# Two more short-lived places in SBUF for streamed weight units, and a new rule for choosing a place

## The diff under test

The diff adds a place, `spare7`, which lies in the 8 KB below `spare5`. To keep it clear of other tensors, `o_rs` moves from behind `o_sq` into the window of tensors that are dead by then, and `spare6` starts one such tensor lower. The lists get 24 places in place of 23. Places 22 and 23 can be filled from the end of the recurrence's history product (half 98, unit 49) and take no unit from 64 on. Where two places come free at the same half, the one that has to be given up first is now taken; before, it was the one with the lower number.

```diff
 FIRST_FREE = [0] * RING + [LAST["IV", 3] + 1] * 2 + [LAST["XR", 0] + 1] * 2 + [LAST["F", HEADS - 1] + 1] * 4
-FIRST_FREE += [HIST_AT[1] + 3] * 2 + [HIST_AT[1] + 1] * 2 + [LAST["IV", 2] + 1, LAST["XA", 0] + 1, HIST_AT[1] + 1]
-LAST_HELD = [HALVES] * (RING + PAIRS) + [LAST["U", 0]] * 2 + [HALVES] * 2 + [LAST["U", 14], LAST["U", 6], FIRST["O", 0]]
+FIRST_FREE += [HIST_AT[1] + 3] * 2 + [HIST_AT[1] + 1] * 2 + [LAST["IV", 2] + 1, LAST["XA", 0] + 1] + [HIST_AT[1] + 1] * 2
+LAST_HELD = [HALVES] * (RING + PAIRS) + [LAST["U", 0]] * 2 + [HALVES] * 2 + [LAST["U", 14], LAST["U", 6]] + [FIRST["O", 0]] * 2
@@ place_units
-        i = min((at, i) for i, at in enumerate(free_after) if LAST_HELD[i] > 2 * u)[1]
+        i = min((at, LAST_HELD[i], i) for i, at in enumerate(free_after) if LAST_HELD[i] > 2 * u)[2]
@@ build
+        cursor[0] -= 4 * GH * T
+        o_rs = put("o_rs", [P, GH * T])
...
-        o_rs = put("o_rs", [P, GH * T])
...
-        cursor[0] = after_spare + 3 * 4 * GH * T
+        cursor[0] = after_spare + 2 * 4 * GH * T
         spare.append(put_unit("spare6"))
+        assert cursor[0] <= xs_end - 3 * 4 * UW
+        cursor[0] = xs_end - 3 * 4 * UW
+        spare.append(put_unit("spare7"))
@@ SyncE's program, the wait ahead of a load
-                elif slot_of[u] == RING + PAIRS + 6:
+                elif slot_of[u] >= RING + PAIRS + 6:
                     sp.wait_ge(hist_done, 2)
```

## The program it belongs to

```python
a = rmsnorm(h, norm_mix)
hq, hf, hi, hg, aq, ak, av = split(a @ w_in)       # 2048 x 7168: recurrence (q, f, i, g), attention (q, k, v)
y_hg = hgrn2_mixer(hq, hf, hi, hg, lb, hg_norm)    # gated linear recurrence; hi are its values
y_att = chunk_attention(aq, ak, av, rel_bias)
h = h + concat([y_hg, y_att]) @ w_out              # 2048 x 2048
u = rmsnorm(h) @ w_up                              # 2048 x 11264
uc = conv_b + sum(conv_w[j] * shifted(u, j) for j in range(3))
h = h + (silu(uc[:, :5632]) * uc[:, 5632:]) @ w_down   # 5632 x 2048
h = h + sigmoid(rmsnorm(h) @ w_ple_gate) * (p @ w_ple_proj)
return rmsnorm(h, final_norm)
```

## The kernel as it stood

| | |
|---|---|
| time, median of 3 | 924.72 us (920.93 to 925.99) |
| profiled execution | 926.78 us |
| its span, slowest core | 925.0 us (cores 911.5 to 925.0) |
| TensorE busy | 873.5 us (94%) |
| VectorE busy | 664.2 us (72%) |
| ScalarE busy | 564.9 us (61%) |
| HBM read | 248.16 MB, mean 269 GB/s read and written |
| chain that ended last | PE 67%, DMA 13%, DVE 10%, ACT 3% |

### Its profile

One profiled execution on the slowest core, in us unless ns is written; L12 is line 12 of the kernel. 1 busy time (PEld: TensorE's weight loads), 2 busy tenths in 40 slices (PEclk: granted clock), 3 DMA queues, 4 the chain that ended last, 5 costly groups with the idle time before them and its releaser, 6 DMA issues.

```text
span 925.0 us, 12028 instructions; the slowest of 8 cores (911.5 to 925.0 us)
## 1 busy us (share of the span) xinstructions
PE 873.5 (94%) x4634; PEld 628.6 (68%) x4634; DVE 664.2 (72%) x798; ACT 564.9 (61%) x766; POOL 105.9 (11%) x83
## 2 busy tenths in 40 slices
PE   8997999999999999999999999999999979987785
PEld 6855788877899999999565555555555545444442
DVE  4884444467964433222899999999999989998785
ACT  5873444435322113213687988888888877876775
POOL 0000000001000000000000323333333350000011
PEclk9997999999999999999999999999999998999998
DMA  8999667512246448655999999999999999999992
GB/s 253 329 290 334 226 226 263 193 46 91 91 135 230 134 157 282 223 208 183 332 342 346 340 333 344 348 332 336 346 344 339 332 345 344 340 339 342 344 346 79
DMA packets 38179, 249.47 MB, mean 270 GB/s; under 512 B 4710, under 2 KB 5862, under 8 KB 9062
## 3 DMA queue, kind: packets, MB, share of 16 engines
q1 hardware_dynamic: 37453, 246.85, 78.0%
q10 hardware_dynamic: 669, 1.85, 0.9%
HBM read 248.16 MB, written 0.52 MB: 269 GB/s over the span
## 4 chain that ended last, share of the span: by engine, by line
PE 67%; DMA 13%; DVE 10%; ACT 3%; SPq 2%; issue 2%; POOL 1%; ACTq 0%; POOLq 0%; DVEq 0%
DMA ring<-in_weights 10%; PE bank L1627 10%; PE bank L1629 10%; PE bank L1628 10%; DVE ring_lo L1082 8%; PE bank L1616 6%; PE bank L1591 3%; PE bank L1592 3%; PE bank L1594 3%; DMA ident<-in_eye 3%; PE bank L1492 3%; PE bank L1494 3%; PE bank L1493 3%; PE bank L1541 2%; ACT w_hi L759 2%
## 5 line engine op out<-in xcount | busy, mean ns | idle before, releaser
L1082 DVE TENSOR_TENSOR ring_lo<-ring,w_hi 128x1024 fp32r<-128x1024 f32 x356 | 435.7, 1267 | 89.9 <-ACT w_hi L759 89.2
L759 ACT ACTIVATE w_hi<-ring 128x1024 fp32r<-128x1024 f32 x356 | 364.2, 1056 | 98.2 <-PE bank L1629 41.2
L1627 PE MATMUL bank<-w_hi,n_hi 128*66 128x512 f32 x352 | 139.4, 396 | 0.6 <-DVE n_lo L1321 0.3
L1628 PE MATMUL bank<-w_hi,n_lo 128*66 128x512 f32 x352 | 138.3, 393 | 0.0
L1629 PE MATMUL bank<-ring_lo,n_hi 128*66 128x512 f32 x292 | 114.8, 393 | 0.0
L1642 PE MATMUL bank<-w_hi,f_both 128*128 128x512 f32 x172 | 78.4, 456 | 18.0 <-DVE ring_lo L1082 12.1
L726 POOL TENSOR_TENSOR tap<-tap,tap 128x256 f32<-128x256 f32 x22 | 44.3, 2014 | 374.8 <-DVE tap L1331 373.9
L832 ACT ACTIVATE mixed<-bank,gain 128x264 f32<-128x264 f32 x32 | 15.4, 482 | 115.5 <-PE bank L1594 115.5
L1165 DVE TENSOR_SCALAR mixed<-bank,gain 128x264 f32<-128x264 f32 x32 | 15.8, 492 | 86.8 <-PE bank L1594 86.8
L1642 PEld LDWEIGHTS bank<-w_hi,f_both 128*128 128x128 f32 x172 | 33.9, 197 | 60.7 <-DVE ring_lo L1082 41.0
L1627 PEld LDWEIGHTS bank<-w_hi,n_hi 128*66 128x66 f32 x352 | 48.0, 136 | 35.0 <-DVE ring_lo L1082 4.7
(11 more groups left out here) (249 smaller groups left out, 1533.3 us busy)
## 6 DMA issues: line engine op xcount, KB each, us to landing
ring<-in_weights SPq DMA_DIRECT2D x191, 1024.0 KB, 23.4
spare<-in_weights SPq DMA_DIRECT2D x27, 1024.0 KB, 20.7
ring<-in_x_rows SPq DMA_DIRECT2D x8, 1024.0 KB, 4.8
xs<-in_x SPq DMA_DIRECT2D x6, 512.0 KB, 13.7
ring<-in_weights SPq DMA_DIRECT2D x5, 512.0 KB, 15.3
ring<-in_weights SPq DMA_DIRECT2D x5, 256.0 KB, 10.4
bias<-in_bias SPq DMA_DIRECT2D x1, 1056.0 KB
h<-in_x_own ACTq DMA_DIRECT2D x1, 528.0 KB
```

The lines of the kernel that those rows point to most:

```text
L759: nc.scalar.activation(high_part(n), raw(n), ACT.Copy).then_inc(hi_ready, 1)
L1082: nc.vector.tensor_tensor(low_part(n), raw(n), high_part(n).bitcast(F32), ALU.subtract).then_inc(lo_ready, 1)
L1627: nc.tensor.matmul(out, x_hi[:, kt, t0:t1], hi, start=kt == 0, stop=False)
L1628: nc.tensor.matmul(out, x_lo[:, kt, t0:t1], hi, start=False, stop=False)
```

## Forecast, written ahead of the run

It took the weight stream to bound the kernel from about 430 us to the end of the weights: 924.7 - 6.2 = 918.5 us, put at 919 for small losses, range 915 to 923.5 us.

## Timing with the edit

Faster: a run takes 0.72% less time than it did.

The median is 918.5 us against 924.72 us. The ratio of the changed kernel to the kernel before is 0.9928, with a 95% interval of 0.9914 to 0.9943: 6.7 us less, by the interval between 5.3 and 8.0 us (924.72 times one less the ratio). The prediction said 919, by the sum 918.5. The profiled execution took 919.41 us; its slowest core is now core 3, with a span of 917.6 us, and the others lie between 909.2 and 915.7 us.

A forecast was written before the change was run, and what follows sets the result against it.

The forecast's parts named there:

- the sum: Whole kernel: 924.7 us less 6.2 us, for two weight units of 1.049 MB at 341 GB/s, gives 918.5 us.
- The lead: Weight loads up to unit 81 run two units ahead, 6.2 us of transfer moved into the gap at 380 to 420 us.
- the strongest rival: Where the queue refills, DMA engines idle about two units; time stays 924.5 us or reaches 926; within 0.5% 0.29, slower 0.03.
- what is left of the shortest time: Loads from issue to landing: 15.0 us less 6.2 leaves 8.8 us, above one unit's 3.1 us, so engines should not run dry.
- TensorE's own 200 us: From 500 to 750 us TensorE and VectorE set the pace; gain comes after 700 us, from ScalarE's 19.5 us of waits.
- The reserve taken for VectorE and the short queue: Small loss if VectorE, busy 86 of 100 us, lacks slack, and near 438 us: 919 in place of 918.5 us.
- The step that missed: Once both short-lived places are gone, later loads are issued at the same points as before, into a queue two units shorter.
- A smaller miss: Up to unit 81, all loads run two units ahead of before: 2 x 1.049 MB, 6.2 us of transfer.

## Looking back

### Why the prediction was right, and its steps that missed

The cause of the gain: two weight units (2.1 MB) are loaded before about 430 us, while TensorE is full and the transfers had been waiting for places, and not after it, where the DMA engines are busy without a rest (a share of 0.99 to 1.00 from 440 to 800 us on every core) and the end of the weights sets the end of the kernel. When only this was taken back, by holding the loads of units 64 to 84 to the points at which the kernel before issued them and leaving all else of the change in, the kernel took 923.49 us, a ratio of 0.9988 to the kernel before (0.9971 to 1.0005), where the full change has 0.9928 (0.9914 to 0.9943).

- **The size.** The sum was two units of 1.049 MB at 341 GB/s, 6.2 us, so 918.5 us. Measured were 918.5 us, and 6.7 us by the ratio (5.3 to 8.0); with an interval that wide, that the sum meets the median to the tenth is luck. With the rule of choice alone, which puts the loads one unit ahead, the kernel took 920.53 us: 3.3 us less by the ratio (1.8 to 4.9), against 3.1 us for one unit. None, one and two units ahead give 0, 3.3 and 6.7 us. These are times of the slowest core. The mean span of the eight cores was 916.8 us before, 913.9 us with one unit ahead and 911.6 us with two: 2.9 and 5.2 us less, so the average core keeps a little less than its units' transfer time.
- **Which half of the diff matters.** That one short-lived place was never taken before, because ties went to the lower number, was read from the code. The runs agree: the added place with the old rule took 924.84 us, a ratio of 1.0006 (0.9989 to 1.0023), for neither place is then used, and the rule without the added place already gives half of the gain.
- **The lead survives the loss of its places.** The places can take nothing from unit 64 on, and the strongest rival had the DMA engines idle there and the lead handed back. It does not happen on seven of the eight cores, because the queue was long: on core 0 a load issued between 450 and 475 us landed at the median after 16.0 us before and after 9.7 us with the change, and the engines' share from 430 to 450 us is 0.99 to 1.01 on those seven. On core 4 it is 0.93, and 0.67 from 430 to 434 us, some 1.3 us without transfers: the reserve was used up there, in a core that was not the slowest. I had put what is left of the shortest time, of the loads issued from 440 us on, at 15.0 - 6.2 = 8.8 us. It is 9.0 us on core 0, which gave the 15.0, but that core was not the one to look at: over the eight cores the shortest time was 11.0 us before and is 6.5 us after.
- **TensorE's own 200 us do not swallow it.** Between 500 and 700 us TensorE is busy 199.5 of 200 us, and nothing runs faster there. But the lead lies in SBUF meanwhile, and is paid out after 700 us, where ScalarE waits for weights: 18.1 us on average of the eight cores before, 12.0 us after. These averages, of one execution each, are rougher than the times: with the place alone, which changed no time, it was 16.1 us, and with the rule alone, which gained 3.3 us, 17.0 us. They agree with where the lead is paid out and don't show its size.
- **The reserve taken for VectorE and the short queue** (0.5 us, from 918.5 to 919) is too small for these runs to tell. VectorE is busy 87.0 of the 100 us from 800 us on in core 0, where it was 86.2.
- **The step that missed.** The prediction said that once the two places are gone, later loads are issued at the same points as before. By the placement lists they are not. With the new order of places, one that closes at unit 139 has its last turn with unit 121 and not 139, so 18 loads, units 140 to 157, each wait for one unit more. The median time to landing from 600 to 650 us, on average of the eight cores, fell from 25.4 to 16.7 us, 8.7 and not the 6.2 us of the lead. The kernel with the loads held, which has this order without the lead, had 22.2 us, 3.2 less than before: about one unit. It cost nothing that these runs can tell, for the shortest time there was still 13.2 us.
- **A smaller miss.** The prediction had all loads up to unit 81 run two units ahead. By the lists, units 68 to 76 and 80 are, most others up to unit 82 are one ahead, and 66 and 78 are not ahead at all. What counts for the time is how far the transfers are ahead when the gap ends: 6.0 us of queue at 450 us, two units.

Two statements of the Trainium skill bear on this. HBM Reference, section Specifications (TRN2), gives about 358 GB/s for each core when both cores of a pair stream; the trace agrees as to order and lies a little lower, with 331 to 348 GB/s in every slice from 440 us up to the one before the last, before and after, and a mean of 341 GB/s from 440 to 700 us. Perfetto Trace Analysis, section Optimization Strategy, says that where the most contended engine changes over time, interleaving the regimes may help; the trace agrees: 2.1 MB carried from the regime of the stream into that of TensorE were worth 6.7 us.

### What to carry to other kernels

Where a streamed kernel has a stretch in which TensorE is full and the transfers wait for places, followed by one in which the stream never rests, a place in the first is worth its unit's transfer time (3.1 to 3.3 us for 1.05 MB here), even if it closes before the second begins. By this account it holds as long as the time from issue to landing at that point is longer than the lead; no run here went beyond that, and core 4, with 1.3 us of idle transfers, came nearest. Look at the shortest value over all cores, from the first load behind the gap on, and look for the last idle moment of the transfers: what is loaded before it is the lead. Before adding a place, list which places the allocator really takes, and where ties come up choose the one that closes first: about half of this gain (3.3 of 6.7 us) was a place that lay there unused.

### What the runs showed that had not been expected

- A change of places far upstream moves the loads of another stage. By the new order one place has its last turn 18 units earlier, and in the kernel whose loads of units 64 to 84 were held back the queue is 3.2 us shorter at 600 to 650 us (25.4 to 22.2 us, mean of the cores' medians), without a change in the time that is clear of noise. It takes both halves of the diff: by the placement lists neither the new rule alone nor the new place alone moves units 140 to 157.
- The gap is not at the same time on all cores. Before, the stretch from 380 to 390 us moved 74 GB/s on core 0, the slowest, but 255 GB/s on core 7, whose stretch of 390 to 400 us moved 75. After, it was 290 to 374 GB/s on all eight. The windows of before, of core 0 from 380 to 430 us and of core 7: even there, where the share was the highest of the eight, it was 0.63, which leaves 18 of 50 us, room for both units (6.2 us) on every core.

```profile
380.00:430.00 50.00, 50.00 (x424) 49.87 (x423) 12.37 (x17) 10.84 (x17) 0.00 (x0) 1.00 0.43 152
```

```profile
380.00:390.00 10.00, 10.00 (x85) 9.94 (x85) 0.54 (x2) 0.48 (x1) 0.00 (x0) 1.00 0.75 255
380.00:430.00 50.00, 50.00 (x425) 49.63 (x425) 11.57 (x16) 11.54 (x17) 0.00 (x0) 1.00 0.63 194
```
